# Another order of weight loads in a two-block transformer kernel: modulation pieces ahead of output weights, compressed-block pieces by halves, late loads around the last expert step

**Profile.** The page is one execution under the profiler, slowest core; times in us unless marked ns, Lnnn a source line. Parts: engine busy times, 40 slices in busy tenths (PEclk is TensorE's granted clock), DMA queues, the critical chain, the costliest instruction groups (busy, mean ns, idle before and its releaser), DMA issues.

```text
span 2107.5 us, 23498 instructions
## 1 busy us (share of the span) xinstructions
PE 1986.9 (94%) x8903; PEld 1334.2 (63%) x8903; DVE 960.3 (46%) x1857; ACT 643.2 (31%) x1219; POOL 154.4 (7%) x164
## 2 busy tenths in 40 slices
PE   7989889995999998988999999999899999999998
PEld 3468576572333334445788888865456877888886
DVE  6564544334112122584465555542125757545554
ACT  2672621241111112358332222210125643222222
POOL 1000000020111110104100000020000010000001
PEclk9999999997999999989999999999998999999999
DMA  9545125346999777110222322222421012223211
GB/s 324 192 111 185 55 80 181 135 187 240 417 399 361 284 299 260 40 40 19 102 81 80 120 80 107 93 80 80 167 81 41 1 41 94 106 80 120 80 40 40
DMA packets 104501, 290.95 MB, mean 138 GB/s; under 512 B 13461, under 2 KB 24419, under 8 KB 91344
## 3 DMA queue, kind: packets, MB, share of 16 engines
q1 hardware_dynamic: 92384, 266.60, 34.2%
q0 software_dynamic: 11008, 20.69, 3.2%
q10 hardware_dynamic: 1008, 2.29, 0.3%
HBM read 329.64 MB, written 24.69 MB: 168 GB/s over the span
## 4 chain that ended last, share of the span: by engine, by line
PE 85%; DVE 7%; DMA 3%; ACT 2%; issue 2%; POOL 0%; SPq 0%; ACTq 0%; DVEq 0%; POOLq 0%
PE bank L1336 15%; PE bank L1338 15%; PE bank L1337 15%; PE bank L1253 10%; PE bank L1720 8%; PE bank L1746 4%; PE bank L1295 3%; PE bank L1307 2%; PE bank L1321 2%; PE bank L1930 1%; PE bank L1776 1%; PE bank L1540 1%; PE bank L1704 1%; DVE top L3160 1%; DMA weight_ring<-in_w_ada 1%
## 5 line engine op out<-in xcount | busy, mean ns | idle before, releaser
L1338 PE MATMUL bank<-hidden_high,weights_low 128*128 128x512 f32 x896 | 351.5, 392 | 0.0
L1336 PE MATMUL bank<-hidden_high,weights_high 128*128 128x512 f32 x704 | 276.7, 393 | 12.5 <-DVE weights_low L2629 6.4
L3053 DVE TENSOR_TENSOR weights_low<-weight_ring,weights_high 128x1024 fp32r<-128x1024 f32 x128 | 161.2, 1260 | 269.7 <-ACT weights_high L2177 269.7
L1337 PE MATMUL bank<-hidden_low,weights_high 128*128 128x512 f32 x640 | 249.7, 390 | 0.0
L2177 ACT ACTIVATE weights_high<-weight_ring 128x1024 fp32r<-128x1024 f32 x128 | 135.6, 1060 | 324.2 <-PE bank L1338 324.2
L1336 PE MATMUL bank<-normed_high,weights_high 128*128 128x512 f32 x512 | 201.7, 394 | 3.9 <-DVE weights_low L3053 3.9
L1338 PE MATMUL bank<-normed_high,weights_low 128*128 128x512 f32 x512 | 200.4, 391 | 0.0
L1337 PE MATMUL bank<-normed_low,weights_high 128*128 128x512 f32 x512 | 200.4, 391 | 0.0
L1338 PEld LDWEIGHTS bank<-hidden_high,weights_low 128*128 128x128 f32 x896 | 170.2, 190 | 35.9
L1253 PE MATMUL bank<-arena,weight_ring 128*128 128x512 f32 x396 | 175.2, 596 | 0.7 <-DVE hT L3154 0.7
L1720 PE MATMUL bank<-weight_ring,arena 128*64 128x512 f32 x464 | 171.4, 599 | 4.7 <-issue 2.8
(11 more groups left out here) (498 smaller groups left out, 3064.3 us busy)
## 6 DMA issues: line engine op xcount, KB each, us to landing
weight_ring<-in_w_up SPq DMA_DIRECT2D x16, 2048.0 KB, 8.5
weight_ring<-in_w_down SPq DMA_DIRECT2D x16, 2048.0 KB, 7.7
weight_ring<-in_w_gate SPq DMA_DIRECT2D x29, 1024.0 KB
weight_ring<-in_w_up SPq DMA_DIRECT2D x29, 1024.0 KB
weight_ring<-in_w_ada SPq DMA_DIRECT2D x12, 2048.0 KB, 12.9
weight_ring<-in_w_down SPq DMA_DIRECT2D x19, 1024.0 KB
hT<-in_w_down SPq DMA_DIRECT2D x19, 1024.0 KB
weight_ring<-in_w_in SPq DMA_DIRECT2D x7, 2048.0 KB, 13.9
```

The costliest lines, as they stand in the source:

```text
L1336: pe.matmul(dst, high, rhs_high, start=first, stop=False)
L1337: pe.matmul(dst, high, rhs_low, start=False, stop=False)
L1338: return pe.matmul(dst, low, rhs_high, start=False, stop=last)
L3053: dve.tensor_tensor(piece_half(w_lo, ch, q), piece_of(ch, q), piece_half(w_hi, ch, q).bitcast(F32), ALU.subtract).then_inc(s_wlo, 1)
```

**Old kernel.**

| | us |
|---|---|
| median of three runs | 2119.8 (2113.51 to 2120.31) |
| the profiled execution's own time | 2109.21 |
| its span in the profile | 2107.5 |
| TensorE matmuls busy | 1986.9 (94%) |
| VectorE busy | 960.3 (46%) |
| ScalarE busy | 643.2 (31%) |
| share of TensorE in the chain that ended last | 85% |
| share of DMA in it | 3% |

**Reference program.**

```python
def first_block(x, c, ...):
    c_act = jax.nn.silu(c)
    mod = c_act @ w_ada + b_ada                      # [1, 6 * 1024]
    sh1, sc1, gt1, sh2, sc2, gt2 = jnp.split(mod, 6, axis=-1)
    h = modulate(rms_norm(x, g_mix), sh1, sc1)       # x: [512, 1024]
    ...
    merged = sigmoid(gate_a) * (o_a @ w_oa) + sigmoid(gate_b) * (o_b @ w_ob)
    x = x + gt1 * (merged @ w_out)
    # 32 experts of width 256 in 4 groups, two experts for each token; then rms_norm with g_final
    x = x + gt2 * hierarchical_moe(modulate(rms_norm(x, g_ffn), sh2, sc2), ...)

def compress_blocks(raw, n_cmp, pos, w1, w2):        # w1: [32 * 128, 256], w2: [256, 128]
    blocks = raw[:, idx] + pos
    flat = blocks.transpose(...).reshape(B, n_cmp, N_KV_GROUPS, CMP_LEN * HEAD_DIM)
    return jax.nn.gelu(flat @ w1) @ w2

def second_block(x, ...):
    x = x + dsa_mixer(rmsnorm(x, g_attn[0]), a_w_in, ...)     # latents, index keys and head weights
    x = x + sq_relu_mlp(rmsnorm(x, g_mlp[0]), w_up[0], w_down[0])
    kv = shared_kv(x, w_kv_shared, ...)              # calls compress_blocks for k and for v
    x = x + nsa_mixer(rmsnorm(x, g_attn[1]), rel_bias, kv, b_w_in, b_w_o)   # b_w_in: [1024, 1048]
    x = x + sq_relu_mlp(rmsnorm(x, g_mlp[1]), w_up[1], w_down[1])
    return rmsnorm(x, g_final)
```

**Patch.** The chunk of modulation weights 7 goes ahead of the first gate weights, and chunk 9 ahead of the first output weights `o_w` 0. The four compressed-block chunks are loaded as k0, v0, k1, v1 and no more as k0, k1, v0, v1; the slots of k0 and v0 are free for the next loads after position 15, told by a semaphore of its own, and `n_in` 1 now comes ahead of `cmp2_w`. The weights `d_in` of the sparse attention wait for the down projection of expert step 21 in place of 22. The first two of the four token tiles of `y_one` and of `y_two` are loaded by one DMA each, so there are six loads in place of eight.

```diff
--- before.py
+++ after.py
@@ -233,12 +233,12 @@
         for j in range(4):
             group(("oa", 4 * c + j))
             group(("ob", 4 * c + j))
+    chunk(("ada", 7), last=G[("mod", 7)])
     chunk(("in_ga", 0), last=G[("gates", 3)])
-    chunk(("ada", 7), last=G[("mod", 7)])
     chunk(("in_gb", 0), last=G[("gates", 7)])
     chunk(("ada", 8), last=G[("mod", 8)])
+    chunk(("ada", 9), last=G[("mod", 9)])
     chunk(("o_w", 0), 2, last=G[("ob", 3)])
-    chunk(("ada", 9), last=G[("mod", 9)])
     chunk(("in_ga", 1), last=G[("gates", 11)])
     chunk(("in_gb", 1), last=G[("gates", 15)])
     chunk(("ada", 10), last=G[("mod", 10)])
@@ -299,12 +299,12 @@
             group("norm_kvs", 2)
         group(("kvs", c), 2 if c == 0 else 6)
         chunk(("kvs_w", c))
-    for n in "kv":
-        for half in range(2):
-            chunk(("cmp1_w", n, half))
+    for half in range(2):
+        for n in "kv":
+            chunk(("cmp1_w", n, half), last=at[0] - 1 + half)
     group("cmp1")
-    for this in chunks[-4:]:
-        this[1] = at[0] - 1
+    chunk(("n_in", 1), last=0)
+    chunk("cmp2_w", 2, last=0)
     group("gate_rows")
 
     def after_query(i):
@@ -314,12 +314,11 @@
         if i == 1:
             group("cmp2k")
             group("cmp2v")
-            chunk("cmp2_w", 2)
-        if i == 3:
-            chunk(("n_in", 1))
 
     cmp_schedule(lambda i: group(("nq", i)), after_query, lambda i: group(("cS", i)), lambda i: group(("cT", i)),
                  lambda i: group(("cV", i)))
+    chunks[W[("n_in", 1)]][1] = G[("nq", 3)]
+    chunks[W["cmp2_w"]][1] = G["cmp2v"]
     chunk(("n_in", 0), last=G[("nq", H - 1)])
     pair_attention("nsa")
     for c in range(2):
@@ -510,6 +509,7 @@
         s_sel = sem("selection_ready")
         s_bm = sem("dsa_bias_ready")
         s_blk = sem("cmp_blocks_ready")
+        s_chalf = sem("first_cmp_weights_used")
         s_ch = sem("cmp_hidden_turned_ready")
         s_h1 = sem("nsa_normed_ready")
         s_ng = sem("nsa_gates_ready")
@@ -931,12 +931,12 @@
             put_ada(5)
             put_ada(6)
             put("in_v", [(0, kt(w_in, 1440, 512))])
+            put_ada(7)
             put(("in_ga", 0), [(0, kt(w_in, 1952, 512))])
-            put_ada(7)
             put(("in_gb", 0), [(0, kt(w_in, 2976, 512))])
             put_ada(8)
+            put_ada(9)
             put_o_w(0)
-            put_ada(9)
             put(("in_ga", 1), [(0, kt(w_in, 2464, 512))])
             put(("in_gb", 1), [(0, kt(w_in, 3488, 512))])
             put_ada(10)
@@ -1023,7 +1023,7 @@
             load_down(2)
             load_down(4)
             sp.wait_ge(s_bexp, 1)
-            for b in range(STEPS):
+            for b in range(STEPS - 1):
                 sp.wait_ge(mm_done, done(G[("moe_GU", b)]))
                 for n in range(2 * b + ESLOTS, min(2 * b + ESLOTS + 2, 2 * STEPS)):
                     load_gate_up(n)
@@ -1037,12 +1037,15 @@
             c = slot(W["d_in"])
             counted[0] += 1
             dw = ws(c, (KD, 520))
-            sp.wait_ge(mm_done, done(G[("moe_D", STEPS - 2)] + 1))
+            sp.wait_ge(mm_done, done(G[("moe_D", STEPS - 3)] + 1))
             sp.dma_start(dw[:, :, 0:448], kt(d_in, 0, 448)).then_inc(loaded[c % SLOTS], 16)
             sp.dma_start(dw[:, :, 448:520], kt(d_in, 384, 72)).then_inc(loaded[c % SLOTS], 16)
             for q in range(2):
                 sp.wait_ge(s_yst[q], 16 * (STEPS // 2 - q))
-            for t in range(NT):
+            for k, y in enumerate((y_one, y_two)):
+                sp.dma_start(y[:, 0:2, :], y_dram[k * T:k * T + 2 * P, :].rearrange("(t p) d -> p t d", p=P))\
+                    .then_inc(s_y[0], 16)
+            for t in range(2, NT):
                 for k, y in enumerate((y_one, y_two)):
                     sp.dma_start(y[:, t, :], y_dram[k * T + t * P:k * T + t * P + P, :]).then_inc(s_y[t], 16)
             sp.wait_ge(mm_done, done(G["moe_out"] + KD - 1))
@@ -1069,11 +1072,12 @@
             mlp_loads(0)
             for c in range(3):
                 put(("kvs_w", c), [(0, kt(a["w_kv_shared_2"], 512 * c, 512))])
-            for n in "kv":
-                for half in range(2):
+            for half in range(2):
+                for n in "kv":
                     put(("cmp1_w", n, half), [(0, kt(a[f"cmp_w1_{n}_2"][2048 * half:2048 * half + 2048, :]))])
+            sp.wait_ge(s_chalf, 1)
+            put(("n_in", 1), [(0, kt(a["b_w_in_2"][0], 512, 536))])
             put("cmp2_w", [(0, kt(a["cmp_w2_k_2"])), (256, kt(a["cmp_w2_v_2"]))])
-            put(("n_in", 1), [(0, kt(a["b_w_in_2"][0], 512, 536))])
             put(("n_in", 0), [(0, kt(a["b_w_in_2"][0], 0, 512))])
             for c in range(2):
                 put(("n_o_w", c), [(0, kt(a["b_w_o_2"][0], 512 * c, 512))])
@@ -1949,6 +1953,8 @@
                     last = pe.matmul(psum(g)[64 * n:64 * n + 62, 0:256], cmp_blk[:, n, j, :],
                                      ws(c, (16, 256))[:, j % 16, :], start=(j == 0), stop=(j == CLEN - 1),
                                      skip_group_check=True)
+                if j == CLEN // 2 - 1:
+                    last.then_inc(s_chalf, 1)
             last.then_inc(mm_done, 1)
             pe.wait_ge(s_h1, 2 * KD)
             cw = W[("n_in", 1)]
@@ -3039,7 +3045,7 @@
             dve.tensor_copy(stat_fold[64:96, 3:4], fold4[64:96, 2:3])
             dve.tensor_copy(stat_fold[96:128, 4:5], fold4[96:128, 2:3]).then_inc(s_dsel, 1)
             for t in range(NT):
-                dve.wait_ge(s_y[t], 32)
+                dve.wait_ge(s_y[0 if t < 2 else t], 32)
                 dve.tensor_tensor(y_one[:, t, :], y_one[:, t, :], y_two[:, t, :], ALU.add).then_inc(s_ysum, 1)
             for j in range(KD):
                 add_to_x(G["moe_out"] + j, j, gate=modT[:, 40 + j:41 + j])
```

**Estimate beforehand.** The prediction took TensorE, busy for 94% of the span, to bound the kernel. Gains of 8 us (gates), 8 us (compressed blocks) and 2.5 us (experts) sum to 18.5 us, giving 2101 us, range 2093 to 2110.

**Effect.** The edit saved 0.89% of the run time.

| | before | after |
|---|---|---|
| median of three runs, us | 2119.8 (2113.51 to 2120.31) | 2098.9 (2094.01 to 2098.94) |
| the profiled execution's own time, us | 2109.21 | 2094.01 |
| its span, us | 2107.5 | 2092.2 |
| TensorE matmuls busy, us | 1986.9 | 1984.5 |

The ratio, the time after over the time before, is 0.9911 with a 95% interval of 0.9885 to 0.9937: the kernel became faster, by 20.9 us in the medians.

What follows compares the result with a forecast made beforehand.

Steps and rivals of the forecast that it cites:

- the clock: Gates stage: after TensorE's 5.9 us stand, some ten matmuls take 0.43 us in place of 0.23, about 2 us more.
- the scatter: End of the experts: step 22's scatter shares the DMA engines with d_in's 2 MB; issuing d_in 11 us earlier gains 2 us.
- the merged loads: End of the experts: two issues of 0.45 us fewer before the last load of y give up to 0.9 us.
- Gates: Gates stage: modulation chunk 9 lands ten us earlier, VectorE waits some 3 us, TensorE no longer; 8 us gained.
- Compressed blocks: Compressed-block stage: n_in 1 goes out after position 15, TensorE waits about 1 us in place of 9.04; 8 us gained.
- Experts: End of the experts: d_in out of the scatter's way and two issues fewer for y, together 2.5 us gained.
- The other side: d_in holds step 23 up to 9 us, n_in 1 slows v1 equally, lower clocks eat gates' gain: 2128 us; slower 0.02.

**Why the prediction was right, and where a term missed.**

The prediction was 2101 us, within 2093 to 2110, from 18.5 us gained in three places; measured were 2098.9 us and 20.9 us gained. It named the places and what TensorE waits for in each rightly, but three terms of its sum were off: the clock, the scatter and the merged loads. That the total came within 2 us is in part luck: the three runs of the kernel before had the median 2119.8 us, 25 further ones 2113.7 us, and they scatter over 15 us. The stages, read from the traces, are the better measure.

**The main cause of the measured 20.9 us is that three loads no longer start late or collide.** A load in the ring of four slots was issued just when its user was ready, behind another load or at the end of the stage ahead, and TensorE stood idle for it; in the case of `d_in`, the large load (2.1 MB) slowed a small store that was being waited for. With each part put alone on the kernel before, the ratios were 0.9966 (order of the modulation chunks), 0.9963 (`d_in` one expert step earlier) and 0.9955 (the compressed-block part), whose product is 0.988; the whole change measured 0.9911 (0.9885 to 0.9937). In the traces the gates stage is 7.8 us, the end of the experts 3.9 us and the compressed-block stage 9.7 us shorter.

**Gates: forecast 8 us, measured 7.8.** The step was that modulation chunk 9, no longer behind 2 MB of output weights, lands ten us earlier, that VectorE still waits about 3 us and TensorE no more. It went out at 280.07 us in place of 284.51 and VectorE took it up at 289.60 us in place of 297.11, in an execution that ran 2.1 us later just ahead of it: 9.6 us earlier. VectorE's wait fell from 11.2 to 1.6 us; the 12.14 us that the prediction called its wait are the load's from issue to landing. TensorE's wait of 5.9 us vanished. The rest, 1.9 us, goes with the clock. The windows view gives the window in us, its length, busy us and count of TensorE, weight loads, VectorE, ScalarE and GpSimd, then the granted clock, the DMA share and GB/s. Before:

```profile
290.00:300.00 10.00, 5.35 (x24) 4.06 (x22) 2.75 (x5) 2.08 (x4) 0.00 (x0) 0.89 0.63 233
300.00:310.00 10.00, 8.73 (x35) 7.27 (x36) 5.42 (x7) 0.00 (x0) 0.00 (x0) 0.76 0.00 0
```

and after:

```profile
290.00:300.00 10.00, 10.00 (x49) 8.40 (x48) 7.87 (x11) 3.09 (x4) 0.00 (x0) 1.00 0.30 112
300.00:310.00 10.00, 10.00 (x47) 8.03 (x47) 0.00 (x0) 0.00 (x0) 0.00 (x0) 1.00 0.00 0
```

The granted clock (the third number from the end) was 0.76 behind the stand, TensorE between its levels of 1.2 and 2.4 GHz, and 1.00 with no stand. Before, behind the stand, six matmuls in a row took 0.43 us each, at the low level, and those after 305 us took 0.23 us, at the high one. Two of them in the chain (start us, us, what):

```profile
302.06 0.43 PE bank L1337
304.95 0.24 PE bank L1338
```

The Trainium skill, "TensorE: Matmul & The Clock Gate", section "Wait — 56ns, not 53.3ns?", gives 426.7 ns at 1.2 GHz and 215.7 ns at 2.4 GHz from start to start for 512 columns. By that, the trace agrees at the low level (0.43 us) and lies a little above at the high one (0.23 us).

**Compressed blocks: forecast 8 us, measured 9.7.** The step was that the weights `n_in` 1 of the next matmuls, the gate rows, issued after position 15 of 32 and no more at the end, land just as TensorE is done. The sync engine's timeline has the issue in the changed kernel, 8.3 us ahead of the end of the compressed-block matmuls:

```profile
1487.24 0.37 SPq L876 DMA_DIRECT2D weight_ring<-in_b_w_in  x1
```

The load landed after 9.3 us, 1.3 later than the 8.0 us that it took before, with 1.2 us of it beside the end of another load, that of v1, the second half of v's weights. The idle time fell from 9.0 to 1.0 us, as forecast. The term that was too small is the clock: the prediction counted it in the gates and left it out here. The windows view, before:

```profile
1500.20:1509.20 9.00, 0.02 (x1) 0.00 (x0) 0.42 (x1) 0.38 (x1) 0.00 (x0) 0.64 0.87 305
1509.20:1512.90 3.70, 3.64 (x17) 0.75 (x17) 0.00 (x0) 0.00 (x0) 0.00 (x0) 0.50 1.05 387
```

and after:

```profile
1495.60:1496.60 1.00, 0.00 (x0) 0.03 (x1) 0.42 (x1) 0.38 (x1) 0.00 (x0) 1.00 0.07 21
1496.60:1498.50 1.90, 1.90 (x17) 0.52 (x17) 0.00 (x0) 0.00 (x0) 0.00 (x0) 1.00 0.83 208
```

After 9 us of idling the gate rows ran at a clock of 0.50, the 1.2 GHz level, and took 3.64 us; after 1 us they ran at 2.4 GHz and took 1.92. That is the missing 1.7 us. That the halves' new order brings nothing by itself held: with the order kept but the loads released only at the end, TensorE idled 8.2 us again and the gate rows took 3.64 us. The new order is what gives `n_in` 1 a slot that is free at half time; this is read from the ring's rule, and no run released the slots early in the old order. The last piece v1 landed no later for it (8.25 us on the chain, before 8.16), with `n_in` 1 issued 7 us behind it.

**Experts: forecast 2.5 us, measured 3.9, and by other terms than forecast.** That `d_in` shares the DMA engines with the scatter of step 22 was right, but priced at 2 us where it was 4.3: the scatter took 7.66 us with `d_in` in flight and 3.34 without. This scatter is the last one, and the loads of `y` wait for it; of the 24 steps the last is not scattered, its output is added from the core's own memory. With the load of `d_in` put one step earlier alone, the stage was 4.1 us shorter. The second term, up to 0.9 us from two issues fewer ahead of the last load of `y` and counted with 0.5, did not come: from the first issue to the last addition it took 12.77 to 13.43 us in six kernels with eight loads, 12.89 and 13.30 us in the two with six. So the number of issues does not set it; that the 4.2 MB do is the likely reading. The merged first tiles come later. With the merge alone on the kernel before, the stage took 1.5 us longer; in the changed kernel, undoing it took 0.2 us off the stage. The prediction looked at the last tile only, while TensorE's 64 records of turning (7.41 us in the changed kernel, from 805.17 us) begin with the first.

**The other side.** That `d_in` beside the last down weights would hold step 23 did not come: TensorE's only wait ahead of the last down projection was 0.7 us for ScalarE, with `d_in` early or late. Nor did lower clocks take the gates' gain back. The sum of 18.5 us fell 2.9 us short of the stages' 21.4: 1.7 us of clock and 2.3 us of scatter were missing, while the part behind the scatter, for which 0.5 us of gain were counted, became 0.4 us longer (17.12 us from the first issue of `y` on, before 16.69), and the gates were 0.2 us too high. Of the 0.4 us the merge explains 0.2; the rest is less than the kernels with eight loads differ among themselves (16.29 to 16.95 us).

**What to carry to other kernels.**

In a ring of weight slots served in one strict order, look for the load whose issue coincides with the start of its user, and ask which slot could have been free earlier: a piece split by halves frees one at half time. Price a stand of TensorE with the slower matmuls behind it (here 5.9 us less of idling gave back 7.8, and 8.0 us less gave back 9.7). Keep large prefetches off the moment in which a small store is waited for, and do not merge the first tiles of a chain of loads if the consumer can start on one.

**What the runs showed of the hardware.**

The scatter of expert step 22 (128 rows of 4 KB, 0.5 MB, issued by GpSimd) took 3.33 or 3.34 us in the three kernels without `d_in` in flight, and 7.24, 7.41, 7.66, 7.72 and 7.72 us in the five where the sync engine had issued 2.1 MB of `d_in` 1.5 us earlier. The scatter of step 21 moves 0.00 MB in 144 packets by the DMA view, and yet it took 6.5 us in the changed kernel, 1.2 us behind `d_in`, and 4.7 us in the kernel before. The Trainium skill, "DMA: Bandwidth & Descriptors", section "Issuing engines are not separate DMA queues", says that DMAs of the scalar, sync and gpsimd engines run on the same 16 DMA engines and interleave; these rows agree. Its section "Anatomy of one DMA — SWDGE (gpsimd) path" gives a fit of 2.0 us plus the bytes by 436e3 for one DMA of that path, by which an estimate for 0.5 MB is 3.2 us, beside 3.34 us measured here for a store to HBM.
